# State-space scan of an S5 layer: chunk states joined in fours instead of twos before the scan, and copies of the backward entering states moved to ScalarE

**Profile.** How to read it: one execution, slowest core, us unless ns; L and a number is a source line. 1 busy time by engine, 2 the same in 40 slices (tenths; PEclk the granted TensorE clock), 3 DMA queues, 4 the chain that set the end, 5 groups by cost and what they waited for, 6 DMA issues and landing times. The chain is left out here.

```text
span 2375.0 us, 36293 instructions
## 1 busy us (share of the span) xinstructions
PE 2204.4 (93%) x13738; PEld 1839.4 (77%) x13738; DVE 1109.7 (47%) x2422; ACT 788.3 (33%) x2034; POOL 864.9 (36%) x1324
## 2 busy tenths in 40 slices
PE   4999999999999999999999997879979989659998
PEld 3788888888888888888888876757868977657887
DVE  6233333334444444433433343444425599967534
ACT  5233333333333333333343343223223421125221
POOL 0776666666666666661211112220011111221200
PEclk6999999999999999999999998989989999899999
DMA  4122222222222222223222217874345555965553
GB/s 164 49 61 83 83 83 83 83 83 83 89 92 88 92 85 83 83 86 98 62 69 61 61 55 245 303 271 143 116 119 156 152 160 169 272 173 195 177 167 109
DMA packets 147434, 290.15 MB, mean 122 GB/s; under 512 B 33088, under 2 KB 89152, under 8 KB 143936
## 3 DMA queue, kind: packets, MB, share of 16 engines
q1 hardware_dynamic: 147264, 287.86, 38.6%
HBM read 173.81 MB, written 82.54 MB: 108 GB/s over the span
## 5 line engine op out<-in xcount | busy, mean ns | idle before, releaser
L880 PE MATMUL pj<-hT_hi,w_hi 128*128 128x512 f32 (+1 forms) x1752 | 626.3, 357 | 9.7 <-DVE w_lo L728 7.6
L880 PE MATMUL pj<-hT_hi,w_lo 128*128 128x512 f32 (+1 forms) x1752 | 625.0, 357 | 0.0
L880 PE MATMUL pj<-hT_lo,w_hi 128*128 128x512 f32 (+1 forms) x1752 | 623.9, 356 | 0.0
L627 POOL TENSOR_TENSOR att_sw<-att_sw,att_rope 128x1280 f32<-128x1280 f32 x48 | 201.4, 4195 | 543.5 <-DMA att_sw<-att_t 543.3
L880 PEld LDWEIGHTS pj<-hT_hi,w_hi 128*128 128x128 f32 x1752 | 331.9, 189 | 60.5 <-DVE w_lo L728 9.9
L880 PEld LDWEIGHTS pj<-hT_lo,w_hi 128*128 128x128 f32 x1752 | 332.0, 189 | 45.8
L880 PEld LDWEIGHTS pj<-hT_hi,w_lo 128*128 128x128 f32 x1752 | 331.7, 189 | 44.5
L651 ACT ACTIVATE att_pr<-att_pr,att_stats 128x128 f32<-128x128 f32 (+2 forms) x480 | 213.1, 448 | 278.8 <-DVE att_stats L742 278.8
L689 ACT COPY att_t<-pj 128x512 f32<-128x512 f32 (+1 forms) x216 | 108.0, 507 | 314.4 <-PE pj L880 314.4
L728 DVE TENSOR_TENSOR w_lo<-w_raw,w_hi 128x1024 fp32r<-128x1024 f32 x74 | 95.3, 1288 | 148.7 <-ACT w_hi L640 148.7
L606 POOL TENSOR_TENSOR att_prod<-att_power,att_ab 128x128 f32<-128x128 f32 x416 | 161.5, 420 | 8.4
(11 more groups left out here) (266 smaller groups left out, 3958.0 us busy)
## 6 DMA issues: line engine op xcount, KB each, us to landing
w_raw<-in_w_att_dram SPq DMA_DIRECT2D x72, 512.0 KB, 3.6
att_sw<-att_t SPq DMA_DIRECT2D x192, 160.0 KB, 4.0
o_scratch<-att_o SPq DMA_DIRECT2D x24, 640.0 KB, 5.6
comb_o<-o_scratch SPq DMA_DIRECT2D x24, 640.0 KB, 6.7
placed_f<-att_place SPq DMA_DIRECT2D x8, 1024.0 KB, 4.5
e_scratch<-att_place SPq DMA_DIRECT2D x8, 1024.0 KB, 4.5
comb_fpre<-placed_f SPq DMA_DIRECT2D x16, 512.0 KB, 5.6
f_scratch<-comb_ft SPq DMA_DIRECT2D x16, 512.0 KB, 4.1
```

Of the source, the lines that this page charges most:

```text
L627: pool.tensor_tensor(sw[:], sw[:], rope[:, 1], ALU.mult).then_inc(sin_done, 1)
L880: last = pe.matmul(pj[:, c % 3, 0:n], w[:, which, kt], h[:, kt, lo:lo + n], start=(r == 0), stop=(r == CHUNK_MMS - 1))
```

**Starting point.**

- time, median of 3: 2372.21 us (2371.62 to 2378.02)
- span of the profiled execution: 2375.0 us
- TensorE busy: 2204.4 us (93%)
- VectorE busy: 1109.7 us (47%)
- ScalarE busy: 788.3 us (33%)
- GpSimd busy: 864.9 us (36%)
- states evicted: 1767.8 to 1906 us of the span
- scan on VectorE: 1910.0 to 2037.7 us
- first product with entering states: 2043.1 us
- last product with entering states: 2124.4 us
- TensorE's granted clock, 2040 to 2060 us: 0.71

**Reference program.**

```python
def _ssm_direction(u, a_re, a_im, log_step, b_re, b_im, c_re, c_im):
    # u: (B, S, G=64, Cg=16); a: (G, P=64); abar = exp(dt * a), bb = discretized b
    ...
    def step(carry, uc):                       # one chunk after the other
        h0r, h0i = carry
        bu_re = jnp.einsum('btgc,gpc->btgp', uc, bb_re)
        bu_im = jnp.einsum('btgc,gpc->btgp', uc, bb_im)
        _, _, hr, hi = lax.associative_scan(_complex_affine_combine, (ar_full, ai_full, bu_re, bu_im), axis=1)
        hr = hr + pw_re * h0r[:, None] - pw_im * h0i[:, None]
        hi = hi + pw_re * h0i[:, None] + pw_im * h0r[:, None]
        y = jnp.einsum('btgp,gcp->btgc', hr, c_re) - jnp.einsum('btgp,gcp->btgc', hi, c_im)
        return (hr[:, -1], hi[:, -1]), y
    ...

def _ssm_mixer(hn, w_in, ...):
    proj = hn @ w_in
    u, z = proj[..., :SSM_WIDTH], proj[..., SSM_WIDTH:]
    y_fwd = _ssm_direction(ug, ...)                                  # parameters [0]
    y_bwd = jnp.flip(_ssm_direction(jnp.flip(ug, axis=1), ...))      # parameters [1]
    y = (y_fwd + y_bwd).reshape(bsz, s, SSM_WIDTH) + d * uf
    gl = jax.nn.gelu(y)
    y = gl * jax.nn.sigmoid(gl @ w_glu + b_glu)
    return (y * jax.nn.silu(z)) @ w_out
```

**Change tried.**

- States are joined in pairs and then in quads right after eviction; the scan runs over quads: 32 steps of four instructions, written out instead of two loops. A third decay level is computed (five squarings instead of four) and stored.
- Completion has two levels (the quad's middle, then the pairs), and runs for all sixteen halves one after the other, without waiting for the output phase.
- VectorE copies the backward entering states of half 0 and of halves 8 to 15, ScalarE those of halves 1 to 7. The first entering buffer lies outside the region of the projection's input, so half 0 is copied while TensorE still projects.
- The output stores of blocks 0 to 3 stay on SyncE's queue, those of blocks 4 to 7 are issued from ScalarE. The loads of blocks 3 and later are issued behind a store.

```diff
--- before
+++ after
@@ -57,9 +57,11 @@
 PC, SCH = PROMPT // L, SAMPLE // L
 GB = 8
 NB = SG // GB
-SCOLS = NC + 3
-SAMPLE_AT = PC + 2
+SAMPLE_AT = PC + 4
+SCOLS = SAMPLE_AT + SCH + 1
 TWO_PI = 6.283185307179586
+
+LEVELS = 3
 
 
 POWER_TASKS = 2 * NB
@@ -282,7 +284,7 @@
         self.eng.wait_ge(self.sem, self.n)
 
 
-PARAM_STEPS = 131
+PARAM_STEPS = 140
 PARAM_TILES = 29
 
 
@@ -370,7 +372,7 @@
     do(pool.tensor_tensor(fi, q3, inv, ALU.mult))
 
     re, im = ar, ai
-    for squaring in range(4):
+    for squaring in range(5):
         do(pool.tensor_tensor(q1, re, re, ALU.mult))
         do(pool.tensor_tensor(q2, im, im, ALU.mult))
         do(pool.tensor_tensor(q3, re, im, ALU.mult))
@@ -378,7 +380,7 @@
         do(pool.tensor_tensor(x2, q3, q3, ALU.add))
         re, im = x1, x2
         if squaring >= 2:
-            level = dec[:, squaring - 2]
+            level = dec[squaring - 2]
             for ri in range(2):
                 do(pool.tensor_copy(level[:, :, 0, ri], re))
             do(pool.tensor_scalar(level[:, :, 1, 0], im, -1.0, None, ALU.mult))
@@ -424,7 +426,9 @@
         params = place[:].rearrange("p r g t c -> p (r g t c)").rearrange("p (n g) -> p n g", g=SG)
         bits = params[:, PARAM_TILES].bitcast(mybir.dt.int32)
         absq = params[:, PARAM_TILES + 1:PARAM_TILES + 3]
-        dec = power[:].rearrange("p n r g c -> p (n r g c)")[:, 0:8 * SG].rearrange("p (v g n r) -> p v g n r", v=2, n=2, r=2)
+        dec = [v.rearrange("p (g n r) -> p g n r", n=2, r=2) for v in
+               (*(power[:, n].rearrange("p r g c -> p (r g c)") for n in range(2)),
+                prod[:, 0:2].rearrange("p j g c -> p (j g c)"))]
         st = m.sb("stats", [P, 2, TILES, HEADS, 2])
         sc = m.ps("sc", [P, 2, 512])
         tr = m.ps("tr", [P, 2, 2, 256])
@@ -546,8 +550,9 @@
                 if proj == 1:
                     sp.wait_ge(param_step, PARAM_STEPS)
                     sp.dma_start(ab_d, params[:, 0:4]).then_inc(param_stored, 16)
-                    sp.dma_start(decay_d, dec).then_inc(param_stored, 16)
-                    sp.wait_ge(param_stored, 32)
+                    for level in range(LEVELS):
+                        sp.dma_start(decay_d[:, level], dec[level]).then_inc(param_stored, 16)
+                    sp.wait_ge(param_stored, 16 * (LEVELS + 1))
                     sp.dma_start(ab[:], ab_d).then_inc(seed_in, 16)
                 if 1 <= proj <= POWER_TASKS + 1:
                     load_seed(proj - 1)
@@ -1367,11 +1372,11 @@
 
 
 
-TURN = 8
 QG = 4
 TAPS = 2 * L - 1
 TAP_ROWS = P // QG
-PAIR_COLS = NC // 2 + 1
+PAIR_COLS = (SCOLS - 1) // 2
+QUAD_COLS = (SCOLS - 1) // 4
 
 
 def carry_over(dve, done, base, before, after, decay, tmp):
@@ -1398,6 +1403,7 @@
     NT = 2 * KT
     SETS = 4
     KERNEL_TILE = NB + 1
+    ACT_HALVES, SP_BLOCKS = 8, 4
     HALVES = SG // QG
     with ExitStack() as ctx:
         m = Mem(nc, ctx, "front")
@@ -1410,7 +1416,7 @@
             at += 4 * math.prod(shape[1:])
             return tile
 
-        en = placed("entering", [P, 2, 4, 2, NC])
+        en_late = placed("entering", [P, 4, 2, NC])
         yb = placed("y", [P, 2, GB, NC])
         e_more = [placed(f"e{b}", [P, 2, GB, L * SC])[:] for b in range(1, SETS)]
         u_more = [placed(f"u_late{b}", [P, GB, NC])[:] for b in range(1, SETS)]
@@ -1422,8 +1428,10 @@
         ot = m.sb("ot", [P, TOK])
         ub = m.sb("ub", [P, GB * NC])
         fm = m.sb("f", [P, 2, QG * 2 * P])
-        dec = m.sb("decay", [P, 2, SG, 2, 2])
+        dec = m.sb("decay", [P, LEVELS, SG, 2, 2])
+        en = (m.sb("entering_first", [P, 4, 2, NC])[:], en_late[:])
         pair_tmp = m.sb("pair_tmp", [P, 2, QG, 2, PAIR_COLS])
+        quad_tmp = pair_tmp[:, :, :, :, 0:QUAD_COLS]
         t1, t2 = (pair_tmp[:, j].rearrange("p g r n -> p (g r n)")[:, 0:4 * SG]
                   .rearrange("p (g r n) -> p g r n", r=2, n=2) for j in range(2))
 
@@ -1449,13 +1457,20 @@
         k_done, k_out, k_skip, k_stored = (m.sem(n) for n in ("k_done", "k_out", "k_skip", "k_stored"))
         late_in = [m.sem(f"late_in{b}") for b in range(SETS)]
         y_stored = [m.sem(f"y_stored{b}") for b in range(2)]
-        en_fwd, en_bwd, y_done, y_out, whole = (m.sem(n) for n in ("en_fwd", "en_bwd", "y_done", "y_out", "whole"))
+        en_fwd, y_done, y_out, whole = (m.sem(n) for n in ("en_fwd", "y_done", "y_out", "whole"))
+        en_first, en_mid, en_last = (m.sem(n) for n in ("en_first", "en_mid", "en_last"))
         block = ctx.enter_context(m.block())
 
         def kernels_after(n, c):
 
             q = len(CHUNKS) * (n - KERNEL_TILE) + c
             return q if 0 <= q < HALVES else None
+
+        def y_store(eng, b):
+
+            for t in range(L):
+                eng.dma_start(y_scratch[b, :, t].rearrange("(g c) n -> c g n", c=SC),
+                              yb[t * SC:(t + 1) * SC, b % 2]).then_inc(y_stored[b % 2], 16)
 
         @block.sync
         def _(sp):
@@ -1525,19 +1540,25 @@
                     kernel_load(0)
                     kernel_load(1)
             sp.wait_ge(done, 3 * NT)
-            for b in range(1, SETS):
+            for b in range(1, SETS - 1):
                 late_load(b)
-            for b in range(NB):
-                if b + SETS < NB:
-                    sp.wait_ge(y_done, GB * (b + 1))
-                    late_load(b + SETS)
+            for b in range(SP_BLOCKS):
                 sp.wait_ge(y_out, GB * (b + 1))
-                for t in range(L):
-                    sp.dma_start(y_scratch[b, :, t].rearrange("(g c) n -> c g n", c=SC),
-                                 yb[t * SC:(t + 1) * SC, b % 2]).then_inc(y_stored[b % 2], 16)
+                y_store(sp, b)
+                if b + SETS - 1 >= SETS:
+                    sp.wait_ge(y_done, GB * b)
+                late_load(b + SETS - 1)
+            sp.wait_ge(y_done, GB * SP_BLOCKS)
+            late_load(NB - 1)
             sp.wait_ge(stored, 16 * (GB * NB + NT - NB))
             for b in range(2):
                 sp.wait_ge(y_stored[b], 16 * L * NB // 2)
+
+        def backward(q):
+
+            g, rows = slice(QG * q, QG * q + QG), slice(64, P)
+            return ((en[q % 2][rows, :, :, 0:PC], st[rows, g, :, 0:PC][:, :, :, ::-1]),
+                    (en[q % 2][rows, :, :, PC:NC], st[rows, g, :, SAMPLE_AT:SCOLS - 1][:, :, :, ::-1]))
 
         def part(g, rows):
             return ps[rows, g % 4, 0:2 * NC].rearrange("p (r n) -> p r n", r=2)
@@ -1578,11 +1599,20 @@
                         act.copy(st[0:64, g, :, 1:1 + PC], src[:, :, 0:PC]).then_inc(fwd, 1)
                         act.copy(st[0:64, g, :, SAMPLE_AT + 1:SCOLS], src[:, :, PC:NC]).then_inc(fwd, 1)
             for g in range(SG):
-                b = g // GB
+                b, q = g // GB, g // QG
+                if g % QG == 0 and q + 1 < ACT_HALVES:
+                    act.wait_ge(whole, 8 * (q + 2))
+                    if q >= 1:
+                        act.wait_ge(y_done, QG * q)
+                    for dst, src in backward(q + 1):
+                        act.copy(dst, src).then_inc(en_mid, 1)
                 act.wait_ge(y_done, g + 1)
                 if g % GB == 0 and b >= 2:
                     act.wait_ge(y_stored[b % 2], 16 * L * (b // 2))
                 act.activation(yb[:, b % 2, g % GB], ps[:, g % 4, 0:NC], ACT.Gelu_apprx_tanh).then_inc(y_out, 1)
+                if g % GB == GB - 1 and b >= SP_BLOCKS:
+                    act.wait_ge(y_out, GB * (b + 1))
+                    y_store(act, b)
 
         @block.gpsimd
         def _(pool):
@@ -1602,14 +1632,15 @@
                         pool.wait_ge(k_out, 2 * (q + 1))
                         tap0 = kk[:, (L - 1) * SC:L * SC]
                         pool.tensor_tensor(tap0, tap0, sk[q % 2], ALU.add).then_inc(k_skip, 1)
-            pool.wait_ge(done, 3 * NT)
-            for q in range(SG // 4):
+            for q in range(HALVES):
+                if q == 1:
+                    pool.wait_ge(done, 3 * NT)
                 if q >= 2:
-                    pool.wait_ge(y_done, 4 * (q - 1))
-                pool.wait_ge(whole, 4 * (q + 1))
-                g = slice(4 * q, 4 * q + 4)
-                pool.tensor_copy(en[0:64, q % 2, :, :, 0:PC], st[0:64, g, :, 0:PC]).then_inc(en_fwd, 1)
-                pool.tensor_copy(en[0:64, q % 2, :, :, PC:NC], st[0:64, g, :, SAMPLE_AT:SCOLS - 1]).then_inc(en_fwd, 1)
+                    pool.wait_ge(y_done, QG * (q - 1))
+                pool.wait_ge(whole, 8 * (q + 1))
+                g = slice(QG * q, QG * q + QG)
+                pool.tensor_copy(en[q % 2][0:64, :, :, 0:PC], st[0:64, g, :, 0:PC]).then_inc(en_fwd, 1)
+                pool.tensor_copy(en[q % 2][0:64, :, :, PC:NC], st[0:64, g, :, SAMPLE_AT:SCOLS - 1]).then_inc(en_fwd, 1)
 
         @block.vector
         def _(dve):
@@ -1625,18 +1656,21 @@
                 dve.wait_ge(fwd, 2 * QG * (q + 1))
                 dve.wait_ge(bwd, 2 * QG * (q + 1))
                 if q >= 1:
```

(83 more changed lines are left out.)

**After the run.** The edit hardly moved the run time (+0.24%).

The changed kernel takes 2378.84 us (median of 18 runs, 2373.21 to 2385.68) against 2373.33 for the one before: a ratio of 1.0024 with a 95% interval of 1.0017 to 1.0031. It is slower, by about 5.5 us, where 2352 was forecast. The profiled execution took 2384.45 us, with a span of 2382.6, and is one of the longer ones; its stage is only 3 us longer than before when both are counted from the first eviction of states (1769.2 us here, 1767.8 before) to the last store's issue (2133.2 and 2128.7).

What follows compares the result with a forecast made beforehand. Halving the scan was to end VectorE's limit, leaving DMA to bound the output phase: 65 us of transfers until 2098, plus 7 and 4 us, ends near 2109 instead of 2129, gaining 20 us: 2352 us, 8 in 10 between 2344 and 2361.

Steps and rivals of the forecast that it cites:

- the size of a quad instruction: Quad joins on VectorE: 16 times 4 instructions of about 0.45 us, half of 0.83, an estimate.
- 29 us in VectorE's idle time: Quad joins during eviction: 29 us added on VectorE, which has 9 us free in 20.
- delay the scan by 4: Before the scan: only the last quad joins, 4 us, delay it; it should end near 1976 us.
- eleven halves ahead: Start of output phase: completion, 5.1 us a half, is eleven halves ahead when TensorE arrives at 2033 us.
- half of 127: The scan on VectorE: the change halves it, from 127 us.
- the forecast's 2109 us: End of output phase: DMA bytes take 65 us, until 2098; last block (7 us) and store (4 us) end near 2109.
- The stores that ScalarE issues cost what was said: Late output blocks: stores hold back GELU about 4 us each, beyond TensorE's 3.3 us lead; 1 to 4 us in all.
- The way to the other side: Eviction: added joins make evictions late, TensorE's projections wait all 29 us, time 2381 us; slower was given 0.02.
- idle third: VectorE before the change: a third of its time idle, said to speak against late evictions and 2381 us.
- its expectation: Run without quad joins after eviction: 2369 to 2373 us if these joins alone made TensorE 5.5 us late.

**Why the prediction was wrong.**

**The main cause of the outcome.** The change lost what it had gained because TensorE stood still for 18.1 us in the middle of the output phase, waiting for VectorE's copy of the backward entering states of half 8 (a half is four of the 64 groups). VectorE's queue holds that copy behind the completions of all sixteen halves, and these ended at 2095 us, when TensorE had wanted the copy since 2078. Two things make the stop together: the order of the queue, and completions slower than forecast. Each was taken away alone. With the same copies placed between the completions the kernel took 2367.3 us, and with all of them moved to ScalarE 2361.4, against 2378.8 for the change as it stands. With the order kept, but the quad instructions made faster by an 8-byte distance between their elements, it took 2357.8 (this kernel works on other columns, so its output differs: it shows a price, and is no repair).

**The step that failed: the size of a quad instruction.** The forecast took a joining instruction of 328 elements for half of the one with some 650, about 0.45 us instead of 0.83. In the trace of the changed kernel no such instruction takes less than 0.71 us; those that GpSimd left alone took 0.75 in the mean. Quads are four columns of float32 apart, so successive elements lie 16 bytes apart; pairs lie 8. With the same number of elements 8 bytes apart the instruction took 0.49 us, so it is the distance and not a fixed cost that made it slow. The Trainium skill ("SBUF — State Buffer", section "Specifications (TRN2)") says that SBUF, the memory that holds the tiles, has 16-byte cachelines, and that full bandwidth needs at least two hits in a line; these numbers agree, 0.49 us with two elements in each line and 0.73 with one. The kernel before held a hint: its scan instructions, whose elements lie over 500 bytes apart, took 0.61 us for 256 elements where 648 took 0.83 (VectorE, 1909 to 2040 us, by form):

```profile
L1643 DVE TENSOR_TENSOR front_pair_tmp<-states,front_decay 128x256 f32<-128x256 f32 x16 | 9.8, 612 | 0.0
```

The size went into the sum twice. In the eviction the joins were to add 29 us in VectorE's idle time; the 64 instructions took 62.5 us. These are the groups of that kernel by form, VectorE, 1765 to 1922 us (busy us, mean ns):

```profile
L1391 DVE TENSOR_TENSOR states<-states,front_pair_tmp 128x328 f32<-128x328 f32 x16 | 18.5, 1157 | 0.0
L1388 DVE TENSOR_TENSOR front_pair_tmp<-states,front_decay 128x328 f32<-128x328 f32 x16 | 15.9, 996 | 0.5
...
L1393 DVE TENSOR_TENSOR states<-states,front_pair_tmp 128x328 f32<-128x328 f32 x16 | 14.2, 885 | 0.6
L1389 DVE TENSOR_TENSOR front_pair_tmp<-states,front_decay 128x328 f32<-128x328 f32 x16 | 13.9, 869 | 0.0
```

VectorE had no idle time left, the last states were evicted 143.7 us after the first instead of 137.8, and the scan ended near 1984 us instead of 1976. Each completion took 7.1 us instead of 5.1. And so the last completion, for which the sum gives 1976 + 16 x 5.1 = 2058 us, came at 2095. With the joins left out of the eviction altogether (the output is then another) the kernel took 2366.8 us: about 12 us is what they cost in all, where the forecast had them delay the scan by 4; what their mis-sizing alone cost was not measured by itself.

**A term that was put at nothing: collisions with GpSimd.** The distance is only part of the excess. Of the 64 quad instructions of the eviction 57 took 0.72 to 0.81 us and seven took 2.77 to 2.92; each of the seven overlaps GpSimd's split of a weight tile, and together they are 14.6 us longer than at the mean of the others. From 1984 to 2100 us 17 of the 128 completing instructions took 0.92 to 2.92 us, 12.2 us too much in all, and every one of them overlaps an instruction of GpSimd, two of them a split and the others a copy of the forward entering states. Of the 2.0 us by which a completion missed its forecast, that is some 0.8; the rest is its four quad instructions, at 0.74 us instead of 0.45.

**The dependency that was not named.** The forecast said that completion would be eleven halves ahead when TensorE arrived, and read from this that no copy would be late. It never asked what stands before each copy in VectorE's queue. For halves 8 to 15 that is all sixteen completions, so the question was when the last ends, not how far ahead the first are. At 2058 us the answer would have done no harm, which is what the run with the 8-byte distance shows: its completions ended near 2070, and the stop was 3.6 us. At 2095 it cost the whole gain.

**What held.** The scan took 61 us, half of 127, as forecast. That operands and stores would then set the end of the output phase held in the main in the runs without the stop: the forecast's 2109 us is 341 us after the first eviction, and with faster quad instructions the last store was issued at 344 us, with the copies on ScalarE at 347. In the latter TensorE waited 1 to 4.6 us for the operands of four blocks. The gain left was near the one forecast: with faster quad instructions the time was 2357.8, inside the forecast's 2344 to 2361, and 6 us above its 2352. The stores that ScalarE issues cost what was said, at the upper end: eight of them hold ScalarE for 3.7 us, and TensorE then waits 1.3 us at the start of each of blocks 5 to 7. This is ScalarE's timeline in the changed kernel, with its queue's issues:

```profile
2113.03 0.30 ACT L1612 ACTIVATE front_y<-front_states_ps 128x160 f32<-128x160 f32 x1 [0.51 <-PE front_states_ps L1782]
2113.37 3.72 ACTq L1472 DMA_DIRECT2D ys_scratch<-front_y  x8
2117.19 0.89 ACT L1612 ACTIVATE front_y<-front_states_ps 128x160 f32<-128x160 f32 x4 [3.85 <-PE front_states_ps L1782]
```

**The way to the other side.** It was named with the wrong place: late evictions delaying TensorE's projections by all 29 us of the joins, for 2381 us. That the time came out near it is luck. TensorE stayed busy through the projections of the eviction (19.7 to 20 us in 20) and reached the output phase 269.0 us after the first eviction instead of 264.8, 4 us late at most: with the copies on ScalarE, and the same eviction, it came at 264.5. The loss lay some 165 us behind the eviction. The "idle third" of VectorE that was to speak against it was larger before the change, 9 us in 20, and the joins and collisions filled all of it.

What stays open: no run took GpSimd's part away by itself; in the traces the stage is 3 us longer and the medians are 5.5 apart, and the other 2 us are not traced to anything; and the 2 us by which the run without the quad joins beat its expectation is not explained.

**What to carry to other kernels.**

Halving a chain of dependent steps by joining neighbours first doubles the distance between the elements of what follows: price the new instructions by that distance, not by their count of elements, or lay the states out so that the joined ones are neighbours (a layout that no run here tried). When work is taken out of a loop with its consumer to run "ahead of use", every later instruction on that engine inherits the whole of it: for each one that another engine waits for, write down what stands before it in its queue. A two-input VectorE instruction that moves into time in which GpSimd works should be priced with the collisions.

**What the runs showed of the hardware.**

- With float32 elements 16 bytes apart, a two-input VectorE instruction of 128 x 328 mostly took 0.71 to 0.76 us undisturbed (0.75 in the mean); 8 bytes apart 0.49 to 0.50 in the eviction; and 656 elements 8 bytes apart 0.83. From 328 to 656 elements at 8 bytes that is 1.0 ns an element (0.34 us over 328), and at 16 bytes some 0.24 us more for the same 328.
- A VectorE instruction with two SBUF inputs took as long as if it had stood still until GpSimd's was done. In the changed kernel GpSimd's split of a weight tile ran from 1804.69 us for 2.78 us, and VectorE's instruction that began inside it took 2.77 us instead of 0.73:

```profile
1804.69 2.78 POOL L1621 TENSOR_TENSOR front_wl<-front_raw,front_wh 128x1024 fp32r<-128x1024 f32 x1 [15.48 <-ACT front_wh L1572]
...
1804.37 0.84 DVE L1393 TENSOR_TENSOR states<-states,front_pair_tmp 128x656 f32<-128x656 f32 x1
1805.24 2.77 DVE L1388 TENSOR_TENSOR front_pair_tmp<-states,front_decay 128x328 f32<-128x328 f32 x1
1807.94 0.72 DVE L1389 TENSOR_TENSOR front_pair_tmp<-states,front_decay 128x328 f32<-128x328 f32 x1
```

  Before the change VectorE was idle during seven of the eight splits in the eviction, no joining instruction fell into one, and none of the 64 took more than 0.84 us. After it seven of the 64 quad joins fell into one, which is why they took 62.5 us and not 64 x 0.75 = 48. The Trainium skill ("SBUF — State Buffer", section "SBUF: two separate sides") describes an exclusive lock on a port pair over which VectorE instructions with two SBUF inputs contend with GpSimd instructions that read SBUF, held for a whole instruction; the 2.77 us agree.
- Eight DMA issues of 80 KB each held ScalarE's own queue for 3.7 us, 0.46 us each, and in this time ScalarE did nothing else. Where SyncE's queue was issuing too, the same eight took 4.6 us (copies on ScalarE, 8-byte distance) to 5.4 (copies between the completions).
- After its stop of 18.1 us TensorE had a granted clock of 0.50 (2080 to 2100 us), the lower of its two levels, 1.2 GHz, and four products took 1.27 to 1.41 us instead of 0.71 until 2100.9 us. An estimate of the cost from these rows is 2.4 us on top of the stop: what it did from 2096.06 to 2101.48 us takes 3.0 us at 0.81 a group. The kernel before paid the same behind its own wait of 10.0 us (1.44 and 1.27 us), and so did the one with the 8-byte distance behind 3.6 us (1.41 and 1.27).
